# A hybrid attention block on eight cores: a buffer of its own for the fourth key segment, and rotary products and transposes ahead of the weighing of later segments

## The chip, the cores and the metric

The kernel runs on the 8 cores of one Trainium2 chip. Each core executes the same program on its own view of the sequence, and no core waits for another. The metric is device time in microseconds (us) of the slowest core. TensorE is written PE (its weight loads PEld), VectorE DVE, ScalarE ACT, GpSimd POOL, and SyncE SP; SP issues all the DMAs of the stage that is changed.

## The reference, cut to what matters

The block normalises x, projects it, runs three mixers (sliding-window attention with rotary embedding, an mLSTM, a stick-breaking attention), gates them, and projects back. The changed stage prepares two of the three: the queries and keys of the window, and the mLSTM's states.

```python
# window: queries and keys are normalised and rotated
q_a = _rope(_rmsnorm(_heads(qa, SWA_HEADS), q_norm_g))
k_a = _rope(_rmsnorm(_heads(ka, SWA_KV_HEADS), k_norm_g))
# _rope: concatenate([t1 * cos - t2 * sin, t2 * cos + t1 * sin])

# mLSTM: each stretch of keys gives a local state, the states are chained
c_loc = einsum('bhcl,bhcld,bhcle->bhcde', wexp, kc, vc)
n_loc = einsum('bhcl,bhcld->bhcd', wexp, kc)
c_new = a * c_st + bb * c_loc         # one step of the scan, n_new alike
```

The sequence has 4096 tokens of width 1024, everything is float32, the mLSTM has 4 heads of 96.

## The kernel before, in words

A core owns 4 of 32 tiles of 128 tokens, and sees the keys of all tiles before its own. Five stages follow one another, with a barrier of all engines between them: `project_view` (keys and values of all tiles, to HBM), `project_own` (the core's own queries and gates), `window_and_states`, `stick` (stick-breaking attention) and `local` (window attention, mLSTM output, output projection). Only `window_and_states` and its helper `Segments` are changed.

`Segments` holds keys (`km`, tile `r_km`) and values with ones (`v1`, tile `r_v`) of four stretches of the sequence, called segments 0 to 3; segment 0 has 7 tiles, each of the others 8. Segment 0 is loaded at the end of the stage before. The other three are loaded in this one, as two DMAs each (1536 KB of keys, 1552 KB of values). Before the change there were two pairs of buffers for the three: segment 3 went into the buffers of segment 1.

The stage does two jobs side by side.

- **States.** For each segment the keys are weighed by `cols` (one multiply for each of 4 heads, L1198 on DVE in `weigh_keys` for segments 0, 2 and 3, L1158 on POOL for segment 1), PE multiplies keys by values (`multiply_segment`, L1175, 32 matmuls into `r_dc_ps`, each standing as two records in the trace, so x64), and DVE chains the result into `k_snap` (`update_state`, L1208 for the first, L1205 with 4 instructions for each later one).
- **Rotary.** ACT squares (L1136), DVE sums (L1212), ACT makes the inverse root (L1139, L1141), DVE scales (L1215) and applies the gains (L1220, semaphore `scaled`). Then POOL makes the products with the sine (L1163, four instructions into `r_rot`, semaphore `rotated`), DVE those with the cosine (L1225, two instructions) and their sum (L1228, semaphore `roped_done`), and PE transposes the result (L1188, `r_turn_ps`), which ACT copies out (L1147 to L1150).

Every engine runs its instructions in the order in which they are written; nothing reorders them. So the place of a wait decides what stands behind it. SP's queue issues the constants, the segments, then `inputs.load_first`, which fetches the constants `i_hidden` and `i_ident` and the first two key blocks (`i_k_space`, `i_values`) of the next stage.

Of the kernel before, what the change touches and what calls it, by code (L numbers as in the profile page):

```python
# [13 lines left out]
ALU = mybir.AluOpType  # L14
# [6 lines left out]
P = 128  # L21
# [3 lines left out]
OWN = TILES // CORES  # L25
# [14 lines left out]
SEG = TILES // OWN  # L40

W_KM, W_VM, W_KS, W_VS, W_GATES = 384, 384, 256, 256, 8
VM_ONES = ML_HEADS * (ML_DIM + 1)
# [1006 lines left out]
class Segments:  # L1050
# [4 lines left out]
    def __init__(self, nc, ctx, A, h_own):  # L1055
        self.nc, self.A = nc, A

        count = len(self.tiles(0))
        free = h_own[:].rearrange("p k t -> p (k t)")
        at = count * W_KM  # L1060
        self.km = {0: free[:, 0:at].rearrange("p (c w) -> p c w", w=W_KM)}
        self.v1 = {0: free[:, at:at + count * VM_ONES].rearrange("p (c w) -> p c w", w=VM_ONES)}
        self.loaded = [ctx.enter_context(nc.semaphore(f"seg_in{b}")) for b in range(3)]

    @staticmethod
    def tiles(g):
        return range(max(g * SEG - 1, 0), (g + 1) * SEG - 1)

    def allocate(self, sb):
        for b in (1, 2):  # L1070
            self.km[b], self.v1[b] = sb(f"km{b}", [P, SEG, W_KM])[:], sb(f"v1_{b}", [P, SEG, VM_ONES])[:]
        self.km[3], self.v1[3] = self.km[1], self.v1[1]

    def load(self, queue, g):
        tiles, done = self.tiles(g), self.loaded[g if g < 3 else 1]
        queue.dma_start(self.km[g][:, 0:len(tiles), :], self.A["km"][:, tiles.start:tiles.stop, :]).then_inc(done, 16)
        queue.dma_start(self.v1[g][:, 0:len(tiles), :], self.A["tok"][:, tiles.start:tiles.stop, 0:VM_ONES]).then_inc(done, 16)

    def wait(self, engine, g):
        engine.wait_ge(self.loaded[g if g < 3 else 1], 32 * (2 if g == 3 else 1))  # L1080


def window_and_states(nc, A, own, cols, decay, snap, inputs, segments, moved):
# [5 lines left out]
    H, D, E = ML_HEADS, ML_DIM, ML_DIM + 1  # L1089
    with ExitStack() as ctx:  # L1090
        sb, ps, sem = allocator(nc, ctx, "r_")
# [20 lines left out]
        def angles(at, lo, hi):  # L1112
            _, count, heads, row = at
            return rope[:, row:row + count, lo:hi].unsqueeze(2).to_broadcast([P, count, heads, hi - lo])

        def keys_and_weights(g, h):
            tiles = segment(g)
            return (km[g][:, 0:len(tiles), h * D:(h + 1) * D],
                    cols[:, tiles.start:tiles.stop, 3 * H + h:3 * H + h + 1].to_broadcast([P, len(tiles), D]))

        with nc.Block() as block:
            @block.sync
            def _(sp):
                for dst, src in ((gain, "qk_norm_g"), (eps, "eps"), (ident, "ident"), (rope, "rope")):
                    sp.dma_start(dst[:], A[src]).then_inc(const_in, 16)
                segments.load(sp, 1)
                segments.load(sp, 2)
                sp.wait_ge(dc_done, 2)
                segments.load(sp, 3)
                inputs.load_first(sp)  # L1130
                sp.wait_ge(moved, 16 * 3)
# [20 lines left out]
            @block.gpsimd  # L1152
            def _(pool):

                segments.wait(pool, 1)
                for h in range(H):
                    k, w = keys_and_weights(1, h)
                    nc.gpsimd.tensor_tensor(k, k, w, ALU.mult).then_inc(kw_pool, 1)  # L1158
                pool.wait_ge(const_in, 64)
                pool.wait_ge(scaled, 3)  # L1160
                for at in PARTS:
                    for lo, hi in ((0, HH), (HH, 0)):
                        nc.gpsimd.tensor_tensor(part(rot, at)[:, :, :, lo:lo + HH], part(qk, at)[:, :, :, hi:hi + HH],  # L1163
                                                angles(at, HEAD + lo, HEAD + lo + HH), ALU.mult).then_inc(rotated, 1)

            @block.tensor
            def _(pe):
                def multiply_segment(g):
                    tiles = segment(g)
                    if g >= 2:  # L1170
                        pe.wait_ge(state_done, g - 1)
                    for h in range(H):
                        pe.wait_ge(*((kw_pool, h + 1) if g == 1 else (kw_done, max(g - 1, 0) * H + h + 1)))
                        for c in range(len(tiles)):
                            mm = nc.tensor.matmul(dc(g)[:, h, :], km[g][:, c, h * D:(h + 1) * D], v1[g][:, c, h * E:(h + 1) * E],  # L1175
                                                  start=(c == 0), stop=(c == len(tiles) - 1))
                    mm.then_inc(dc_done, 1)
                multiply_segment(0)
                multiply_segment(1)
                multiply_segment(2)  # L1180
                pe.wait_ge(const_in, 64)
                pe.wait_ge(roped_done, 1)
                for t in range(1 + OWN):
                    if t >= 2:
                        pe.wait_ge(kept, t - 1)
                    first, count = (OWN * 8, 2) if t == 0 else ((t - 1) * 8, 4)
                    for m in range(count):
                        mm = nc.tensor.transpose(turn_ps[:, t % 2, m * P:(m + 1) * P], roped[:, first + 2 * m:first + 2 * m + 2, :].rearrange("p h d -> p (h d)"), ident[:])  # L1188
                    mm.then_inc(turned, 1)
                multiply_segment(3)  # L1190

            @block.vector
            def _(dve):
                def weigh_keys(g):
                    segments.wait(dve, g)
                    for h in range(H):
                        k, w = keys_and_weights(g, h)
                        nc.vector.tensor_tensor(k, k, w, ALU.mult).then_inc(kw_done, 1)  # L1198

                def update_state(g):  # L1200
                    dve.wait_ge(dc_done, g + 1)
                    if g:
                        dve.wait_ge(state_done, g)
                        for h in range(H):
                            ins = nc.vector.scalar_tensor_tensor(out=snap[:, g, h, :], in0=snap[:, g - 1, h, :], scalar=decay[0:D, h, g:g + 1], in1=dc(g)[:, h, :],  # L1205
                                                                 op0=ALU.mult, op1=ALU.add)
                    else:
                        ins = nc.vector.tensor_copy(snap[:, 0], dc(0))  # L1208
                    ins.then_inc(state_done, 1)
# [8 lines left out]
                for x, g in ((part(qk, PARTS[0])[:, :, 0:SWA_HEADS, :], 0), (part(qk, PARTS[0])[:, :, SWA_HEADS:, :], 1), (part(qk, PARTS[1]), 1)):  # L1218
                    _, j, h, _ = x.shape
                    nc.vector.tensor_tensor(x, x, gain[:, g:g + 1, :].unsqueeze(2).to_broadcast([P, j, h, HEAD]), ALU.mult).then_inc(scaled, 1)  # L1220
                update_state(0)
                weigh_keys(2)
                dve.wait_ge(scaled, 3)
                for at in PARTS:
                    nc.vector.tensor_tensor(part(roped, at), part(qk, at), angles(at, 0, HEAD), ALU.mult).then_inc(cos_done, 1)  # L1225
                dve.wait_ge(cos_done, 2)
                dve.wait_ge(rotated, 4)
                nc.vector.tensor_tensor(roped[:], roped[:], rot[:], ALU.add).then_inc(roped_done, 1)  # L1228
                update_state(1)
                weigh_keys(3)  # L1230
                update_state(2)
# [451 lines left out]
```

## Time and profile before

| what | value |
|---|---|
| time, median of the 2 runs shown | 1041.91 us (1006.61 to 1077.22) |
| the profiled execution's own time | 1008.34 us |
| its span, slowest core (core 3) | 1006.6 us |
| spans of all cores | 984.0 to 1006.6 us |
| busy share of the span: PE, DVE, ACT, POOL | 87%, 57%, 40%, 4% |

The span is the time from the first to the last instruction of a core in the profiled execution. Times inside it are counted from its start. The two runs of the table are 1006.61 us and 1077.22 us, and the profiled execution is a third one.

### The profile page before, as it was taken

The page shows a single profiled execution, that of the slowest core. Times are in us where ns is not written, and L with a number is a line of the kernel's source. Part 1 is how long each engine was busy: PE and PEld are TensorE (multiplying, and loading weights), DVE is VectorE, ACT ScalarE, POOL GpSimd, SP SyncE. Part 2 cuts the span into 40 slices and gives each one's busy share as a digit, 9 for nine tenths or more (in the row PEclk, how much of TensorE's full clock was granted, in tenths as well). Part 3 has the DMA queues.
Part 4 walks back from the last instruction along what each step waited for, and adds up shares of the span by engine and source line. Part 5 has one row for each costly group of instructions (what it writes and reads, how often), then busy time and mean ns, then how long its engine had stood idle before and what let it go on. Part 6 is the DMA issues. An engine that isn't in the chain of part 4 may idle for free. (4 is left out here: it accounts for less than half of the span.)

```text
span 1006.6 us, 14982 instructions; the slowest of 8 cores (984.0 to 1006.6 us)
## 1 busy us (share of the span) xinstructions
PE 871.9 (87%) x6286; PEld 796.6 (79%) x6286; DVE 574.0 (57%) x752; ACT 400.2 (40%) x583; POOL 39.0 (4%) x80
## 2 busy tenths in 40 slices
PE   1788999999999999999989999956788888738766
PEld 1778999999999999999978888956566666636655
DVE  5366765556765555676335632044699999635231
ACT  3333424343433434343243353120577777614120
POOL 1000000000000000000000000005000000101000
PEclk9899999999999999999989999987899999959968
DMA  3522223223222242222332346048574450034511
GB/s 109 188 63 103 82 101 114 106 99 102 85 92 85 106 138 88 89 70 82 114 114 87 97 132 211 1 142 254 207 258 162 109 37 2 8 91 16 58 44 42
DMA packets 54532, 102.82 MB, mean 102 GB/s; under 512 B 9088, under 2 KB 36480, under 8 KB 51904
## 3 DMA queue, kind: packets, MB, share of 16 engines
q1 hardware_dynamic: 54464, 101.86, 34.0%
q8 instruction: 50, 0.82, 0.3%
q14 instruction: 18, 0.15, 0.1%
HBM read 69.27 MB, written 29.16 MB: 98 GB/s over the span
## 5 line engine op out<-in xcount | busy, mean ns | idle before, releaser
L347 PE MATMUL a_chan_ps<-a_h_hi,a_wc_hi 128*128 128x256 f32 x640 | 186.8, 292 | 11.1 <-DVE a_h_lo L141 8.5
L348 PE MATMUL a_chan_ps<-a_h_lo,a_wc_hi 128*128 128x256 f32 x640 | 182.5, 285 | 0.0
L349 PE MATMUL a_chan_ps<-a_h_hi,a_wc_lo 128*128 128x256 f32 x640 | 182.3, 285 | 0.0
L361 PE MATMUL a_tok_ps<-a_wt_hi,a_h_hi 128*128 128x264 f32 (+1 forms) x512 | 160.1, 313 | 8.3 <-DVE a_wt_lo L383 8.2
L362 PE MATMUL a_tok_ps<-a_wt_lo,a_h_hi 128*128 128x264 f32 (+1 forms) x512 | 159.1, 311 | 0.0
L363 PE MATMUL a_tok_ps<-a_wt_hi,a_h_lo 128*128 128x264 f32 (+1 forms) x512 | 159.1, 311 | 0.0
L347 PEld LDWEIGHTS a_chan_ps<-a_h_hi,a_wc_hi 128*128 128x128 f32 x640 | 124.3, 194 | 12.5 <-DVE a_h_lo L141 9.2
L348 PEld LDWEIGHTS a_chan_ps<-a_h_lo,a_wc_hi 128*128 128x128 f32 x640 | 124.3, 194 | 0.4
L349 PEld LDWEIGHTS a_chan_ps<-a_h_hi,a_wc_lo 128*128 128x128 f32 x640 | 124.1, 194 | 0.0
L361 PEld LDWEIGHTS a_tok_ps<-a_wt_hi,a_h_hi 128*128 128x128 f32 x512 | 97.1, 190 | 9.0 <-DVE a_wt_lo L383 8.7
L362 PEld LDWEIGHTS a_tok_ps<-a_wt_lo,a_h_hi 128*128 128x128 f32 x512 | 97.2, 190 | 0.0
L363 PEld LDWEIGHTS a_tok_ps<-a_wt_hi,a_h_lo 128*128 128x128 f32 x512 | 96.9, 189 | 0.0
L389 DVE COPY a_km_tok<-a_turn_ps 128x768 f32<-128x768 f32 x16 | 15.3, 957 | 141.8 <-PE a_turn_ps L375 141.8
L1042 DVE TENSOR_TENSOR_SCAN s_left<-s_stay,s_carry,s_zero 128x513 f32<-128x513 f32 x64 | 78.6, 1269 | 1.1 <-ACT s_stay L952 1.1
L96 DVE TENSOR_REDUCE a_col_sum<-a_squares 128x256 f32<-128x2048 f32 x16 | 60.9, 3808 | 25.3 <-ACT a_squares L89 25.3
L417 DVE SCALAR_TENSOR_TENSOR a_conv<-a_km_raw,a_cw,a_conv 128x256 f32<-128x256 f32 x144 | 69.8, 485 | 5.1
L996 PE MATMUL s_t_ps<-i_ident,s_a 128*128 128x128 f32 x320 | 45.6, 287 | 27.1 <-DVE s_a L1045 26.7
L996 PEld LDWEIGHTS s_t_ps<-i_ident,s_a 128*128 128x128 f32 x320 | 35.7, 145 | 37.3 <-DVE s_a L1045 37.1
L612 PE MATMUL b_acc<-b_h_hi,b_w_hi 128*128 128x512 f32 (+1 forms) x152 | 58.9, 388 | 4.8 <-DVE b_w_lo L620 4.8
L612 PE MATMUL b_acc<-b_h_lo,b_w_hi 128*128 128x512 f32 (+1 forms) x152 | 58.3, 383 | 0.0
L612 PE MATMUL b_acc<-b_h_hi,b_w_lo 128*128 128x512 f32 (+1 forms) x152 | 58.2, 384 | 0.0
L280 ACT ACTIVATE a_km_raw<-a_chan_ps 128x256 f32<-128x256 f32 x48 | 18.2, 386 | 92.6 <-PE a_chan_ps L349 92.6
(233 smaller groups left out, 1482.2 us busy)
## 6 DMA issues: line engine op xcount, KB each, us to landing
a_xt<-in_x_view SPq DMA_DIRECT2D x16, 1024.0 KB, 4.9
tok<-a_tok SPq DMA_DIRECT2D x16, 652.0 KB, 3.0
b_w_raw<-in_w_own SPq DMA_DIRECT2D x20, 512.0 KB, 3.6
i_k_space<-ks SPq DMA_DIRECT2D x16, 512.0 KB, 6.2
km<-a_km_tok SPq DMA_DIRECT2D x16, 384.0 KB, 2.7
r_v<-tok SPq DMA_DIRECT2D x3, 1552.0 KB, 16.6
r_km<-km SPq DMA_DIRECT2D x3, 1536.0 KB, 10.5
ks<-a_ks_hi SPq DMA_DIRECT2D x16, 256.0 KB, 2.7
```

The source lines that it names most:

```text
L96: self.nc.vector.tensor_reduce(self.col_sum[:], self.squares[:].rearrange("p k t -> p t k"), AX.X, ALU.add).then_inc(self.summed, 1)
L280: nc.scalar.activation(km_raw[g % 2][:, m, HALO:], chan_ps[:, (g * CHAN_BLOCKS + m) % 3, 0:GROUP], ACT.Copy).then_inc(km_kept, 1)
L347: nc.tensor.matmul(out, wc_hi[:, i, k, :], hi[:, k, :], start=(k == 0), stop=False)
L348: nc.tensor.matmul(out, wc_hi[:, i, k, :], lo[:, k, :], start=False, stop=False)
L349: mm = nc.tensor.matmul(out, wc_lo[:, i, k, :], hi[:, k, :], start=False, stop=(k == KC - 1))
L361: nc.tensor.matmul(out, hi[:, k, t], wt_hi[half][:, k, :], start=(k == 0), stop=False)
L362: nc.tensor.matmul(out, hi[:, k, t], wt_lo[half][:, k, :], start=False, stop=False)
L363: mm = nc.tensor.matmul(out, lo[:, k, t], wt_hi[half][:, k, :], start=False, stop=(k == KC - 1))
L417: nc.vector.scalar_tensor_tensor(out=conv[:, m, :], in0=src[:, m, tap:tap + GROUP], scalar=cw[:, m, tap:tap + 1], in1=conv[:, m, :], op0=A ...
L612: mm = nc.tensor.matmul(out, stationary, moving, start=(k == 0 and n == 0), stop=(k == KC - 1 and n == 2))
L996: mm = nc.tensor.transpose(t_ps[:, r, t, :], a[u % A_RING][:, r, t * P:(t + 1) * P], ident[:])
L1042: nc.vector.tensor_tensor_scan(l[:, r, ::-1], s[:, r, ::-1], zero[:].to_broadcast([P, W + 1]), start, ALU.mult, ALU.add).then_inc(scanned, 1)
```

## The change

The fourth segment gets buffers and a semaphore of its own, so that SP no longer waits for the products of segment 1 (`dc_done`) before it loads segment 3. On POOL the products with the sine stand ahead of the weighing of segment 1, where they stood behind it. On DVE the weighing of segment 2 stands behind the products with the cosine and their sum. On PE the transposes stand ahead of the multiplications of segments 1 and 2. The same instructions are executed on all engines. The lines behind the edits move up by two.

```diff
@@ class Segments @@
-        self.loaded = [ctx.enter_context(nc.semaphore(f"seg_in{b}")) for b in range(3)]
+        self.loaded = [ctx.enter_context(nc.semaphore(f"seg_in{g}")) for g in range(OWN)]
...
-        for b in (1, 2):
-            self.km[b], self.v1[b] = sb(f"km{b}", [P, SEG, W_KM])[:], sb(f"v1_{b}", [P, SEG, VM_ONES])[:]
-        self.km[3], self.v1[3] = self.km[1], self.v1[1]
+        for g in range(1, OWN):
+            self.km[g], self.v1[g] = sb(f"km{g}", [P, SEG, W_KM])[:], sb(f"v1_{g}", [P, SEG, VM_ONES])[:]
...
-        tiles, done = self.tiles(g), self.loaded[g if g < 3 else 1]
+        tiles, done = self.tiles(g), self.loaded[g]
...
-        engine.wait_ge(self.loaded[g if g < 3 else 1], 32 * (2 if g == 3 else 1))
+        engine.wait_ge(self.loaded[g], 32)
@@ window_and_states, sync @@
                 segments.load(sp, 2)
-                sp.wait_ge(dc_done, 2)
                 segments.load(sp, 3)
@@ gpsimd @@
-                segments.wait(pool, 1)
-                for h in range(H):
-                    k, w = keys_and_weights(1, h)
-                    nc.gpsimd.tensor_tensor(k, k, w, ALU.mult).then_inc(kw_pool, 1)
                 pool.wait_ge(const_in, 64)
                 pool.wait_ge(scaled, 3)
                 for at in PARTS:
...
+                segments.wait(pool, 1)
+                for h in range(H):
+                    k, w = keys_and_weights(1, h)
+                    nc.gpsimd.tensor_tensor(k, k, w, ALU.mult).then_inc(kw_pool, 1)
@@ tensor @@
                 multiply_segment(0)
-                multiply_segment(1)
-                multiply_segment(2)
...
+                multiply_segment(1)
+                multiply_segment(2)
                 multiply_segment(3)
@@ vector @@
                 update_state(0)
-                weigh_keys(2)
                 dve.wait_ge(scaled, 3)
...
                 nc.vector.tensor_tensor(roped[:], roped[:], rot[:], ALU.add).then_inc(roped_done, 1)
+                weigh_keys(2)
                 update_state(1)
                 weigh_keys(3)
                 update_state(2)
```

On PE, in the changed stage, the order before was this (`r_dc_ps` receives a segment's product, `r_turn_ps` the transposes):

```order
L1175 MATMUL r_dc_ps<-k_h_own 96x97 x28
L1175 MATMUL r_dc_ps<-r_v1_1,r_km1 96x97 x32
L1175 MATMUL r_dc_ps<-r_v1_2,r_km2 96x97 x32
L1188 MATMUL r_turn_ps<-r_ident,r_roped 128x128 x18
L1175 MATMUL r_dc_ps<-r_v1_1,r_km1 96x97 x32
```

And now it is this, at the same place:

```order
L1173 MATMUL r_dc_ps<-k_h_own 96x97 x28
L1184 MATMUL r_turn_ps<-r_ident,r_roped 128x128 x18
L1173 MATMUL r_dc_ps<-r_v1_1,r_km1 96x97 x32
L1173 MATMUL r_dc_ps<-r_v1_2,r_km2 96x97 x32
L1173 MATMUL r_dc_ps<-r_v1_3,r_km3 96x97 x32
```

The 18 transposes moved ahead of 64 matmuls, and the last segment's now read buffers of their own.

On POOL, in the changed stage, with the semaphores that each waits for, this is the difference:

```order
-L1158 TENSOR_TENSOR r_km1<-r_km1,k_cols 128x8x96 [waits seg_in1]
-L1158 TENSOR_TENSOR r_km1<-r_km1,k_cols 128x8x96 x3
-L1163 TENSOR_TENSOR r_rot<-k_qk,r_rope 128x32x32 [waits r_scaled,r_const_in]
-L1163 TENSOR_TENSOR r_rot<-k_qk,r_rope 128x32x32
-L1163 TENSOR_TENSOR r_rot<-k_qk,r_rope 128x4x32 x2
...
+L1157 TENSOR_TENSOR r_rot<-k_qk,r_rope 128x32x32 [waits r_scaled,r_const_in]
+L1157 TENSOR_TENSOR r_rot<-k_qk,r_rope 128x32x32
+L1157 TENSOR_TENSOR r_rot<-k_qk,r_rope 128x4x32 x2
+L1162 TENSOR_TENSOR r_km1<-r_km1,k_cols 128x8x96 [waits seg_in1]
+L1162 TENSOR_TENSOR r_km1<-r_km1,k_cols 128x8x96 x3
```

The sine products no longer stand behind the wait for segment 1's load.

On DVE, between the first state and the last two, the order before was this:

```order
L1208 COPY k_snap<-r_dc_ps 96x388
L1198 TENSOR_TENSOR r_km<-r_km,k_cols 128x8x96 x4
L1225 TENSOR_TENSOR r_roped<-k_qk,r_rope 128x2048
L1225 TENSOR_TENSOR r_roped<-k_qk,r_rope 128x256
L1228 TENSOR_TENSOR r_roped<-r_roped,r_rot 128x2304
L1205 SCALAR_TENSOR_TENSOR k_snap<-k_snap,k_decay,r_dc_ps 96x97 x4
```

And now it is this:

```order
L1206 COPY k_snap<-r_dc_ps 96x388
L1222 TENSOR_TENSOR r_roped<-k_qk,r_rope 128x2048
L1222 TENSOR_TENSOR r_roped<-k_qk,r_rope 128x256
L1225 TENSOR_TENSOR r_roped<-r_roped,r_rot 128x2304
L1196 TENSOR_TENSOR r_km<-r_km,k_cols 128x8x96 x4
L1203 SCALAR_TENSOR_TENSOR k_snap<-k_snap,k_decay,r_dc_ps 96x97 x4
```

The four multiplies of segment 2 moved behind the three rotary instructions.

## Rows read from the trace of the kernel before

**Rows 1.** Spans and mean granted TensorE clock of the cores

```profile
core 1: 1002.3 us, clock 0.952
...
core 3: 1006.6 us, clock 0.949
```

**Rows 2.** Core 3, 655 to 716 us, waits of SP's queue and PE: us, times, longest

```profile
SPq L1076 <- PE r_dc_ps L1175: 23.9, 1, 23.9
...
PE r_dc_ps L1175 <- POOL r_km L1158: 12.9, 1, 12.9
```

**Rows 3.** Core 3, timeline of DVE: start, duration, instructions, idle before and its end

```profile
664.22 3.17 DVE L1198 TENSOR_TENSOR k_h_own<-k_h_own,k_cols 128x672 f32<-128x672 f32 x4 [35.44 <-PEq L506]
...
674.47 2.69 DVE L1220 TENSOR_TENSOR k_qk<-k_qk,r_gain 128x1536 f32<-128x1536 f32 x3
677.08 0.55 DVE L1208 COPY k_snap<-r_dc_ps 96x388 f32<-96x388 f32 x1
690.93 6.38 DVE L1198 TENSOR_TENSOR r_km<-r_km,k_cols 128x768 f32<-128x768 f32 x4 [13.30 <-DMA r_v<-tok]
697.23 2.61 DVE L1225 TENSOR_TENSOR r_roped<-k_qk,r_rope 128x2048 f32<-128x2048 f32 x2
699.88 2.56 DVE L1228 TENSOR_TENSOR r_roped<-r_roped,r_rot 128x2304 f32<-128x2304 f32 x1
...
706.70 3.56 DVE L1198 TENSOR_TENSOR r_km<-r_km,k_cols 128x768 f32<-128x768 f32 x4 [3.36 <-DMA r_v<-tok]
...
713.49 0.99 DVE L1205 SCALAR_TENSOR_TENSOR k_snap<-k_snap,k_decay,r_dc_ps 96x97 f32<-96x97 f32 x4 [2.33 <-PE r_dc_ps L1175]
```

**Rows 4.** Core 3, timeline of POOL and of PE

```profile
683.09 5.81 POOL L1158 TENSOR_TENSOR r_km<-r_km,k_cols 128x768 f32<-128x768 f32 x4 [164.10 <-DMA r_v<-tok]
688.86 7.63 POOL L1163 TENSOR_TENSOR r_rot<-k_qk,r_rope 128x1024 f32<-128x1024 f32 x4
...
702.58 3.92 PE L1188 MATMUL r_turn_ps<-r_ident,r_roped 128*128 128x128 f32 x18 [3.16 <-DVE r_roped L1228]
707.80 5.65 PE L1175 MATMUL r_dc_ps<-r_v,r_km 128*96 128x97 f32 x64 [1.30 <-DVE r_km L1198]
714.95 0.73 PE L984 MATMUL s_z_ps<-i_k_space,k_qs_hi 64*128 64x512 f32 x4 [1.50 <-PEq L1121]
```

**Rows 5.** Core 3 at 689 and at 692 us: single instructions of POOL and DVE

```profile
688.86 2.34 POOL L1163 TENSOR_TENSOR r_rot<-k_qk,r_rope 128x1024 f32<-128x1024 f32 x1
...
691.16 3.08 POOL L1163 TENSOR_TENSOR r_rot<-k_qk,r_rope 128x1024 f32<-128x1024 f32 x1
691.94 3.11 DVE L1198 TENSOR_TENSOR r_km<-r_km,k_cols 128x768 f32<-128x768 f32 x1
```

**Rows 6.** Core 0 at 688 us: the same two lines, the short sine product

```profile
686.49 1.82 DVE L1198 TENSOR_TENSOR r_km<-r_km,k_cols 128x768 f32<-128x768 f32 x1 [12.75 <-DMA r_v<-tok]
...
687.45 1.17 POOL L1163 TENSOR_TENSOR r_rot<-k_qk,r_rope 128x128 f32<-128x128 f32 x1
```

**Rows 7.** Core 3, five stretches: length, busy PE, PEld, DVE, ACT, POOL; clock, DMA share, GB/s

```profile
684.00:689.80 5.80, 5.17 (x32) 5.17 (x33) 0.00 (x0) 0.00 (x0) 5.80 (x5) 0.50 0.94 358
689.80:694.10 4.30, 4.30 (x50) 4.14 (x49) 3.17 (x2) 0.00 (x0) 4.30 (x2) 1.00 0.05 13
694.10:706.20 12.10, 7.85 (x67) 7.07 (x66) 9.20 (x10) 2.35 (x7) 2.39 (x3) 0.89 0.96 278
706.20:714.50 8.30, 5.95 (x66) 5.51 (x64) 5.45 (x12) 0.66 (x2) 0.00 (x0) 0.96 0.99 360
```

**Rows 8.** Core 1, timeline: segment 3's product

```profile
707.46 7.27 PE L1175 MATMUL r_dc_ps<-r_v,r_km 128*96 128x97 f32 x64 [2.07 <-DVE r_km L1198]
```

**Rows 9.** Core 4, timeline: start of the stage, segment 3's landing, the last state

```profile
660.55 1.63 DVE L1198 TENSOR_TENSOR k_h_own<-k_h_own,k_cols 128x672 f32<-128x672 f32 x2 [35.59 <-PEq L506]
...
696.12 3.56 DVE L1198 TENSOR_TENSOR r_km<-r_km,k_cols 128x768 f32<-128x768 f32 x4 [0.93 <-DMA r_v<-tok]
...
702.92 0.99 DVE L1205 SCALAR_TENSOR_TENSOR k_snap<-k_snap,k_decay,r_dc_ps 96x97 f32<-96x97 f32 x4 [2.34 <-PE r_dc_ps L1175]
```

## The prediction

> **What bounds the kernel now.** I read the spans of the cores first, since the metric is the slowest core: core 3, at 1006.6 us, with core 1 next at 1002.3 [rows 1]. The cores don't wait for each other, so core 3 has to lose time, and only until core 1 is the slowest. The five stages are divided by barriers, and nothing but one stage is changed, so what counts is that stage's length on core 3: from its first DVE instruction at 664.22 us to the end of the last state update at 713.49 + 0.99 = 714.48 [rows 3], 50.3 us. The next stage's first matmul stands at 714.95, behind the barrier [rows 4].
>
> Next I read the waits in it. The longest are PE's 12.9 us for POOL's weighing of segment 1, and 23.9 us in which SP's queue holds back the load of segment 3 until segment 1 is multiplied [rows 2]. POOL itself waits for the load of segment 1, until 683.09, with the sine products queued behind [rows 4]; DVE waits 13.3 us for segment 2, until 690.93, with the cosine products queued behind [rows 3].
>
> Last the timeline, read backward from the end: the last update waits for segment 3's product (PE 707.80 + 5.65 = 713.45 [rows 4]), this for the weighing that starts at 706.70, and this for the load [rows 3]. So **the end hangs on the landing of segment 3**, plus 714.48 - 706.70 = 7.8 us. Beside it the rotary work is done by 706.5 (transposes 702.58 + 3.92 [rows 4]) and is nearly as late. What the edits may give is therefore small from the start: they shorten both legs, and the shorter stage is bounded by what neither shortens, the DMA volume and PE's work.
>
> **The edits, part by part.**
>
> *The load of segment 3.* The table of stretches shows the DMA engines at 13 GB/s from 689.80 to 694.10, and busy (share 0.94 to 0.99) on both sides [rows 7]. That hole is what the wait on SP costs: without it the transfer follows directly on segment 2's. It is 4.3 us, not the 23.9 us that SP's queue waited, because in the other 19.6 us the engines moved segments 1 and 2. So segment 3 lands at 706.70 - 4.3 = 702.4, and this leg would end at 702.4 + 7.8 = 710.2. The key blocks that SP queues behind it move up with it. At the rate of the stretch after it (360 against 278 GB/s [rows 7]) the 3.1 MB would take 3.3 us less; this is the optimistic end.
>
> *The rotary leg.* The sine and cosine products both wait for the gains, done at 674.47 + 2.69 = 677.16 [rows 3]. Now both engines start there. Do they run side by side? The rows say no. POOL's first long product takes 2.34 us alone; the second, 691.16 to 694.24, takes 3.08, and DVE's multiply from 691.94 takes 3.11 where the four of segment 3 take 3.56 together [rows 3, 5]. That is what taking turns would give: POOL held up until DVE's earlier multiply is over, DVE until POOL's is. The short sine product shows 1.17 us, but 0.3 of it lie behind the end of DVE's multiply at 688.31 (687.45 + 1.17 = 688.62 [rows 6]). I therefore add up the two engines' solo times: 2 x 2.34 + 2 x 0.3 on POOL and 2.61 on DVE, 7.9 us. So `rotated` is full at 677.2 + 7.9 = 685.1; with the short ones at their full 1.17 it is 686.8.
>
> The Trainium skill ("SBUF — State Buffer", section "SBUF: two separate sides") says that the port pair which VectorE shares with GpSimd is locked for a whole instruction and the loser blocks fully. Rows 5 agree with it, 3.11 us for a multiply of under 1 us; by a rule of shared bandwidth or of no contention the sine products would be over 2.6 us earlier, and the sum of this forecast would be 2.6 us lower.
>
> Then comes the sum L1228, 2.56 us [rows 3], and POOL has its four multiplies of segment 1 ready (5.81 us [rows 4]; landed at 683.09). POOL needs no signal for them, so I let the first, 5.81 / 4 = 1.45 us, go ahead: sum from 686.6 to 689.2. If DVE is first, 687.7. The transposes take 0.15 us to start and 3.92 [rows 3, 4]: 693.3. That leg, which ended at 706.5, is 13 us shorter.
>
> *What is late next: PE.* It now has nothing to do from the end of segment 0 to the sum, and then everything at once: transposes, and three segments in a row. A segment takes 5.65 us at full clock [rows 4]. The granted clock was 0.50 in 684.00 to 689.80, behind 13 us of idling, and 1.00 after it [rows 7]; core 1's third segment took 7.27 us with part of it at the low level [rows 8]. The transposes will be at the low level as they were; of segment 1 I take a part, 0.7 us between the bounds 0 and 7.27 - 5.65 = 1.6. Chain on PE: 693.3 + 0.7 + 3 x 5.6 (5.65 less the overlap of one tail) = 710.8, and the last update of 0.99 gives **711.8**. POOL's weighed heads (done by about 694.5, taking turns) and DVE's of segment 2 (landed 690.93, needed 699.6) are ready before PE asks for them; segment 3, in at 702.4, is weighed by 706.0, and PE reaches it at 705.2, at four heads in 5.6 us no faster than DVE's 0.96 us a head. If segment 2 lands some us later, because segment 3's packets now run beside its last ones, 4 us of slack cover it.
>
> *The moved weighing of segments 1 and 2* costs nothing by this; its cover is PE's own queue. The fourth pair of buffers and its semaphore add no instruction.
>
> **Sum.** Stage end 714.48 to 711.8, 2.7 us less, against the profiled execution's own 1008.34 us: **1005.6 us**. The two runs shown are 1006.61 and 1077.22, whose median of 1041.91 lies between them and belongs to neither; I stay with the profiled one. Core 1 ends its stage with a product at the low clock [rows 8] and would gain at least as much, so core 3 stays the slowest.
>
> **Rivals.**
>
> *A: the landing of segment 3 decides, and PE is no limit.* The sum goes first (-1.5 us) and segment 1 runs at full clock (-0.7): PE's end is 709.6. Then the load leg's 710.2 is the end, 1004.1 us; with the faster transfer 709.6, 1003.5. For it: which engine is first after `rotated` isn't visible. Against: POOL needs no semaphore there.
>
> *B: PE's chain eats all.* Short products at 1.17 (+1.7) and segment 1 wholly at the low clock (+0.9) give 714.4, 1008.3 us, no gain. For it: core 4 shows how short the stage can be with the old order, 702.92 + 0.99 - 660.55 = 43.4 us, because its third segment landed early, at 696.12 [rows 9]; my new chain takes 711.8 - 664.2 = 47.6 us, so core 4 should get slower by 3 to 4 us. The order helps only a core whose loads are late.
>
> *C, slower than before: POOL's four multiplies all go ahead of the sum.* Then the sum starts at 685.1 + 5.81 = 690.9, not 686.6, and the end is 716.1: 1010.0 us. It is slower than before from a sum that starts 2.7 us later than forecast, at 689.3. Against it: in rows 5 the two engines took turns, neither had two in a row while the other waited.
>
> *D: the wait on SP's queue was covered.* If the earlier request only spreads the same transfers and segment 3 still lands at 706.70, the end is 706.70 + 7.8 again, 1008.3 us. Against: the hole of 4.3 us at 13 GB/s.
>
> **How the numbers follow.** Forecast, 1004.5 to 1007: 0.5. A: 0.2. B or D, no change: 0.17. C: 0.08. The remaining 0.05 is for something that I don't see, such as a key block of the next stage landing too late. The bounds of the terms are 1003.5 and 1010.0; two undisturbed executions shown differ by 1.7 us (1006.61 and 1008.34), which I add below and above: 1001.5 to 1012. All of it lies within 2% (20 us), about what a measurement of this kernel can tell from no change, so "within 2%" gets 0.95, faster 0.02, slower 0.03.
>
> **What the profile after would show.** SP's queue without a wait for PE in this stage; no stretch near 13 GB/s before segment 3 is in, and its weighing possible from about 702. POOL's sine products from 677.2, the first at 2.3 us and DVE's first cosine product at more than 4 where it took 2.3; the sum at 686.6 give or take 1.5. PE idle until about 689, then busy without a gap of over 1 us for some 21 us, and the last update waiting for PE. A stage of 46.5 to 48 us on every core, late loads or not: shorter on core 3, longer on core 4. If DVE and POOL overlap freely, or PE waits again for a segment's load, the forecast is wrong by that.

## The result: slower by about 1%, and the profile after

The changed kernel takes 1016.88 us (median of 11 runs, 1014.48 to 1095.24), the kernel before beside it 1015.12 us (10 runs, 999.97 to 1088.19). Both medians contain executions in which one half of the chip ran at a lower clock, and all ratios and means from here on leave such executions out. The ratio is 1.0115, with a 95% interval from 1.0076 to 1.0153. So the change costs a little over 1%, some 11.5 us. That is within the 2% band, but beyond the forecast's range: 1005.6 us was forecast with 1012 as the upper end. The profiled execution took 1017.87 us against 1008.34.

The spans of the cores [rows 1 has two of them before]:

```profile
core 0: 1010.7 us, clock 0.947
...
core 3: 1016.1 us, clock 0.943
core 4: 1015.9 us, clock 0.941
...
core 6: 1000.9 us, clock 0.952
```

In the kernel before they lay between 984.0 and 1006.6 us, now between 1000.9 and 1016.1. So it is not one slow core: seven of the eight became slower, and core 6 alone did not (1001.6 before).

**The changed stage did what was forecast.** The waits of core 3 from 655 to 716 us, in the columns of rows 2 (us, times, longest):

```profile
PE r_turn_ps L1184 <- DVE r_roped L1225: 16.7, 1, 16.7
DVE k_snap L1203 <- PE r_dc_ps L1173: 6.1, 2, 3.4
...
DVE r_roped L1225 <- POOL r_rot L1157: 3.1, 1, 3.1
```

SP's wait of 23.9 us and PE's 12.9 us for POOL [rows 2] are gone; PE waits for the sum, and the last update for PE. SP issues the loads of segments 2 and 3 one behind the other, with no wait for a semaphore between them (the keys of each; the 14.41 us are the duration of the second issue itself):

```profile
668.19 1.51 SPq L1075 DMA_DIRECT2D r_km<-km  x1
...
670.53 14.41 SPq L1075 DMA_DIRECT2D r_km<-km  x1
```

DVE's timeline, which answers to rows 3:

```profile
665.49 3.16 DVE L1196 TENSOR_TENSOR k_h_own<-k_h_own,k_cols 128x672 f32<-128x672 f32 x4 [35.43 <-PEq L506]
...
678.93 4.74 DVE L1222 TENSOR_TENSOR r_roped<-k_qk,r_rope 128x2048 f32<-128x2048 f32 x2
686.77 3.75 DVE L1225 TENSOR_TENSOR r_roped<-r_roped,r_rot 128x2304 f32<-128x2304 f32 x1 [3.10 <-POOL r_rot L1157]
693.39 4.78 DVE L1196 TENSOR_TENSOR r_km<-r_km,k_cols 128x768 f32<-128x768 f32 x4 [2.87 <-DMA r_v<-tok]
...
703.91 3.57 DVE L1196 TENSOR_TENSOR r_km<-r_km,k_cols 128x768 f32<-128x768 f32 x4 [2.06 <-DMA r_v<-tok]
...
711.74 0.99 DVE L1203 SCALAR_TENSOR_TENSOR k_snap<-k_snap,k_decay,r_dc_ps 96x97 f32<-96x97 f32 x4 [3.37 <-PE r_dc_ps L1173]
```

POOL's, and then PE's, which answer to rows 4; between them POOL's first sine product by itself:

```profile
678.69 7.97 POOL L1157 TENSOR_TENSOR r_rot<-k_qk,r_rope 128x1024 f32<-128x1024 f32 x4 [159.65 <-DVE k_qk L1218]
686.63 8.12 POOL L1162 TENSOR_TENSOR r_km<-r_km,k_cols 128x768 f32<-128x768 f32 x4
```

```profile
678.69 4.69 POOL L1157 TENSOR_TENSOR r_rot<-k_qk,r_rope 128x1024 f32<-128x1024 f32 x1 [159.65 <-DVE k_qk L1218]
```

```profile
690.67 4.23 PE L1184 MATMUL r_turn_ps<-r_ident,r_roped 128*128 128x128 f32 x18 [16.67 <-DVE r_roped L1225]
694.69 17.01 PE L1173 MATMUL r_dc_ps<-r_v,r_km 128*96 128x97 f32 x192
```

The stage is 711.74 + 0.99 - 665.49 = 47.2 us long, 50.3 before [rows 3]. The stretches of rows 7 (PE, PEld, DVE, ACT, POOL busy; clock, DMA share, GB/s):

```profile
684.00:689.80 5.80, 0.00 (x0) 0.00 (x0) 3.03 (x1) 0.00 (x0) 5.80 (x5) 0.50 0.97 339
689.80:694.10 4.30, 3.43 (x16) 2.95 (x17) 1.43 (x2) 1.72 (x6) 4.30 (x3) 0.50 1.08 315
694.10:706.20 12.10, 12.10 (x134) 12.10 (x133) 7.35 (x11) 1.30 (x4) 0.65 (x1) 0.93 1.00 309
706.20:712.70 6.50, 5.50 (x65) 5.34 (x63) 3.13 (x10) 0.00 (x0) 0.00 (x0) 1.00 0.78 285
```

The hole at 13 GB/s [rows 7] is filled, 315 GB/s. Core 4, whose loads were early before [rows 9], now needs 707.78 + 0.99 - 662.28 = 46.5 us instead of 43.4:

```profile
662.28 3.17 DVE L1196 TENSOR_TENSOR k_h_own<-k_h_own,k_cols 128x672 f32<-128x672 f32 x4 [35.59 <-PEq L506]
...
707.78 0.99 DVE L1203 SCALAR_TENSOR_TENSOR k_snap<-k_snap,k_decay,r_dc_ps 96x97 f32<-96x97 f32 x4 [4.45 <-PE r_dc_ps L1173]
```

**The time went in code that nobody touched.** I cut each core's span at the changed stage's first DVE instruction, at its last state update, and at the first matmuls of `stick` and of `local`; medians over the eight cores, from the traces:

| us | until the stage | changed stage | `stick` | `local` | span |
|---|---|---|---|---|---|
| before | 663.9 | 47.1 | 157.2 | 128.4 | 997.2 |
| after | 663.1 | 46.6 | 161.5 | 138.8 | 1010.5 |

On core 3 alone: the stage starts 1.3 us later and is 3.0 shorter, `stick` is 2.1 longer (157.2 to 159.3), `local` 9.2 longer (134.4 to 143.6). Together that is 9.5 us before rounding, as much as the spans differ.

What waits longer in `local` shows in its waits, core 3 from 860 us, first before and then after:

```profile
POOL l_arg L1314 <- DMA l_wq<-rows: 51.4, 2, 35.8
...
POOL k_qk L1314 <- DMA j_wq<-rows: 21.9, 1, 21.9
...
PE l_num_ps L1433 <- DMA k_qk<-tok: 15.9, 1, 15.9
```

```profile
POOL l_arg L1312 <- DMA l_wq<-rows: 58.2, 2, 37.5
...
POOL k_qk L1312 <- DMA j_wq<-rows: 25.6, 1, 25.6
PE l_num_ps L1431 <- DMA k_qk<-tok: 22.9, 1, 22.9
...
PE l_num_ps L1431 <- POOL l_wq L1315: 13.0, 1, 13.0
```

and in the DMA issues (size, median us from issue to landing), before and after:

```profile
k_qk<-tok SPq DMA_DIRECT2D x1, 776.0 KB, 21.3
...
l_wq<-rows SPq DMA_DIRECT2D x2, 192.0 KB, 19.7
```

```profile
k_qk<-tok SPq DMA_DIRECT2D x1, 776.0 KB, 26.7
...
l_wq<-rows SPq DMA_DIRECT2D x2, 192.0 KB, 24.0
```

A small table in HBM, `rows`, is sent to the partitions here by a pair of loads for each of the core's four tiles: 4 of its rows to 128 partitions (`l_arg<-rows`) and 4 others to 96 (`l_wq<-rows`), where every partition reads the same 4 pieces of 512 bytes. The first pair is issued in `stick` (as `k_qk<-rows`, `j_wq<-rows`), the second at the start of `local`, the others later in it. `k_qk<-tok`, the mLSTM's values, stands behind the second pair in the queue, and PE can't begin the mLSTM outputs without it. The stretches of core 3 show what such a load looks like, before and then after, in the columns of rows 7:

```profile
884.00:889.00 5.00, 0.00 (x0) 0.00 (x0) 0.00 (x0) 0.74 (x1) 0.00 (x0) 0.54 0.16 23
889.00:894.00 5.00, 0.00 (x0) 0.00 (x0) 0.00 (x0) 0.00 (x0) 0.00 (x0) 0.50 0.36 62
894.00:899.00 5.00, 2.56 (x12) 2.59 (x13) 0.00 (x0) 0.00 (x0) 2.48 (x2) 0.50 0.89 335
```

```profile
879.00:884.00 5.00, 0.30 (x2) 0.00 (x0) 5.00 (x5) 5.00 (x17) 0.00 (x0) 0.95 0.22 22
884.00:889.00 5.00, 0.00 (x0) 0.00 (x0) 0.23 (x1) 0.94 (x1) 0.00 (x0) 0.50 0.16 20
889.00:894.00 5.00, 0.00 (x0) 0.00 (x0) 0.00 (x0) 0.00 (x0) 0.00 (x0) 0.50 0.20 20
894.00:899.00 5.00, 0.00 (x0) 0.00 (x0) 0.00 (x0) 0.00 (x0) 0.00 (x0) 0.50 0.40 61
```

While the rows come in, the DMA engines deliver 20 to 23 GB/s and PE idles. Then comes `k_qk<-tok`, at 335. Before, the slow part was over in the stretch from 889, after the change in that from 894, 5 us later.

`stick` loses its time at one place. Core 4 in the middle of a group of transposes, PE's timeline:

```profile
816.86 0.33 PE L996 MATMUL s_t_ps<-i_ident,s_a 128*128 128x128 f32 x1 [0.73 <-DVE s_a L1045]
822.47 1.65 PE L996 MATMUL s_t_ps<-i_ident,s_a 128*128 128x128 f32 x7 [5.28 <-issue]
```

PE stops for 5.28 us with no semaphore to wait for ("issue"). Stretches around it (same columns) and the instruction fetches between 815 and 822 us (packets, MB, share):

```profile
805.00:810.00 5.00, 3.60 (x35) 2.79 (x36) 4.90 (x5) 3.83 (x5) 0.18 (x1) 1.00 1.02 22
...
815.00:820.00 5.00, 1.45 (x19) 1.05 (x18) 4.79 (x5) 2.10 (x3) 0.37 (x2) 0.84 0.56 16
820.00:825.00 5.00, 2.53 (x11) 2.08 (x12) 0.51 (x1) 0.84 (x1) 0.00 (x0) 0.50 0.04 7
```

```profile
q8 instruction: 1, 0.02, 0.8%
```

The DMA engines are busy with the first pair of row loads at 16 to 22 GB/s, one 16 KB packet of instructions falls into this time, and PE goes on when the loads have drained. In the kernel before only core 2 showed such a stop of over 1 us (1.3 us), after the change all cores but core 7 did (2.3 to 5.3 us). The Trainium skill ("Runtime: NRT & Kernel Launch", section "Instruction fetch mechanics") says that a sequencer fetches its instructions in blocks of 16 KiB through a DMA queue of its own and that crossing such a boundary is mostly hidden. The size agrees with the packet here. If the stop is such a fetch, which the order of events suggests and no run tried by itself, then it isn't hidden on seven of eight cores.

So the question became: why do row loads, the same code in both kernels, land 7 us later (median of `l_wq<-rows`: 16.3 before, 23.1 after)?

### The profile page after: what moved, and what is told of

Its sections match the earlier page's. It is cut to its first block and busy times, and to the rows that moved or that the text cites. A ratio compares the mean times of both kernels' runs of the same rounds, so it can differ in the third digit from the quotient of the medians.

```text
span 1016.1 us, 14982 instructions; the slowest of 8 cores (1000.9 to 1016.1 us)
## 1 busy us (share of the span) xinstructions
PE 870.0 (86%) x6286; PEld 795.7 (78%) x6286; DVE 575.2 (57%) x752; ACT 400.1 (39%) x583; POOL 40.9 (4%) x80
## 5 line engine op out<-in xcount | busy, mean ns | idle before, releaser
L996 PE MATMUL s_t_ps<-i_ident,s_a 128*128 128x128 f32 x320 | 44.7, 283 | 30.3 <-DVE s_a L1045 27.6
L961 ACT ACTIVATE s_a_t<-s_t_ps 128x1024 f32<-128x1024 f32 x40 | 41.1, 1027 | 36.2 <-PE s_t_ps L996 36.1
## 6 DMA issues: line engine op xcount, KB each, us to landing
r_v<-tok SPq DMA_DIRECT2D x3, 1552.0 KB, 18.9
```

What stands on the lines that cost most here:

```text
L961: nc.scalar.activation(a_t[u % T_RING][:], t_ps[:], ACT.Copy).then_inc(a_t_done, 1)
L996: mm = nc.tensor.transpose(t_ps[:, r, t, :], a[u % A_RING][:, r, t * P:(t + 1) * P], ident[:])
```

## The experiments

Ratios are to the kernel before on the same chip, with the 95% interval; a landing is the time from issue to landing of the first `l_wq<-rows` in `local`, median of the cores.

**1. The kernel before once more.**

> The kernel before, unchanged, against itself. Three theories of the 12 us that the change cost in the stages behind its own (the changed stage came out as forecast, 47.2 us on core 3, but the broadcast loads of rows in the last stage landed 24.4 us after their issue instead of 19.8, and TensorE stood still once in the stick-breaking stage). Theory L, luck: how fast these broadcast loads are differs from one loading of a program to the next, whatever the kernel; then this run can come out anywhere from 0.99 to 1.01, and rows of local's first pair can land at 14 us or at 24 us. Theory B, the edits do it: 1.000 within 0.003.

1009.67 us, ratio 1.0028 [0.9989, 1.0068]; landing 16.8, `local` 127.7. A second profile of the same code shows the early landing again.

**2. Own buffers, no wait on SP, old order.**

```diff
-        self.km[3], self.v1[3] = self.km[1], self.v1[1]
+        for g in range(1, OWN):
+            self.km[g], self.v1[g] = sb(f"km{g}", [P, SEG, W_KM])[:], sb(f"v1_{g}", [P, SEG, VM_ONES])[:]
-                sp.wait_ge(dc_done, 2)
```

> Only the load edit: the fourth segment has its own buffers and semaphore and SP does not wait; the order on GpSimd, VectorE and TensorE is the old one. By the terms of the prediction segment 3 lands 3 to 4 us earlier on the cores where the load was late and the stage ends with it: stage of core 3 about 46 to 47 us. Theory B1 (the earlier and denser loads, or what they shift in allocation, cost the 12 us behind the stage): ratio 1.010. Theory B2 (the new order does): 0.996. Theory L: unrelated to the edit.

1013.65 us, ratio 1.0053 [1.0008, 1.0098]: about half of the loss, and between the two theories. Landing 19.8, `local` 132.2.

**3. New order, shared buffers and the wait kept.**

```diff
                 multiply_segment(0)
-                multiply_segment(1)
-                multiply_segment(2)
                 pe.wait_ge(const_in, 64)
...
                     mm.then_inc(turned, 1)
+                multiply_segment(1)
+                multiply_segment(2)
                 multiply_segment(3)
```

with the same moves of the changed kernel on POOL (the sine products first) and on DVE (`weigh_keys(2)` behind the sum).

> Only the order edits: sine products ahead of the weighing of segment 1, transposes ahead of the products of segments 1 and 2; the fourth segment still shares the buffers of segment 1 and SP waits for its product. Now that product ends some 7 to 8 us later than before (TensorE reaches it behind the transposes), so segment 3 is asked for at about 34 us from the stage's start and lands at about 46 to 48, and the stage takes 54 to 56 us instead of 50: plus 4 to 9 us in the stage. Theory B2: plus 12 more, ratio 1.017 to 1.02. Theory B1: 1.005 to 1.009.

1018.63 us (4 runs), ratio 1.0117 [1.0047, 1.0186], but by another way: the stage grew to 57.2 us (54 to 56 expected), since SP waits until segment 1 is multiplied, and that now comes after the transposes. Landing 18.1, `local` 131.1, not the 138.8 of the change.

**4. The changed kernel again**, on the same chip as 1 to 3.

> The changed kernel again. Theory B: 1.0115 again, local's first pair of rows loads lands at 22 to 24 us on most cores. Theory L: anywhere from 0.997 to 1.012.

1015.72 us, 1.0084 [1.005, 1.0117]; landing 22.4, `local` 138.3. The loss repeats. Neither edit alone makes `local` as long. The intervals of 2 and 4 overlap; that kernel 2 has only a part of the loss is seen more surely in its landing and its `local`.

**5 and 6. The rows held tile by tile**, in the changed kernel and in the one before. The 8 rows of a tile now lie in one piece, so a partition reads its 4 rows as 2048 bytes at once instead of 4 times 512 (in both loads of a pair). The writing takes 8 small DMAs instead of 2; that part of the edit is left out here, and the lines of the table's shape are cut.

```diff
-        rows = self.A["rows"][:, tile * P:(tile + 1) * P]
+        rows = self.A["rows"][tile]
...
-    ... ("rows", (2 * ML_HEADS, SEQ)), ...
+    ... ("rows", (TILES, 2 * ML_HEADS, P)), ...
```

> The changed kernel, with the row arrays held tile by tile in HBM, so that the heads of one tile are contiguous: each broadcast to 128 (or 96) partitions then reads 2048 bytes per partition in one piece, not 4 pieces of 512 bytes from one small place. Theory R (the loss of the change lies wholly in these broadcasts, whose pieces are served one after the other at about 20 GB/s): their landing falls from 22 us to under 12 us, TensorE's waits for k_qk<-tok and for l_wq in the last stage shrink by 10 us or more in sum, the standstill of TensorE in the stick-breaking stage goes, and the kernel is 15 to 30 us faster than before, equally for the changed and the unchanged order. Theory S (the last stage got slower for another reason): little of that, ratio still 1.00 or more.

> The kernel before with the same tile-by-tile row arrays. Theory R: with the broadcasts out of the way, what is left between this and the run above is the changed stage alone, whose length the prediction gave: the changed one 1 to 4 us faster on the slowest core. Theory S: the changed one is again some 10 us slower.

The changed kernel: 979.95 us, ratio 0.9724 [0.9665, 0.9782]. The one before: 984.45 us, 0.9771 [0.9729, 0.9812]. Landings 4.2 and 3.9, `local` 106.2 and 104.4, `stick` 157.2 in both, with no stop in it. I had expected both kernels to gain equally; the changed one gained more, as it had lost more. Core 3 of the changed one:

```profile
k_qk<-tok SPq DMA_DIRECT2D x1, 776.0 KB, 7.4
...
l_wq<-rows SPq DMA_DIRECT2D x2, 192.0 KB, 5.2
```

The loss hung on the row loads: where they are quick, it is gone. The changed kernel in this layout also beats both others, the kernel before by some 26 us.

**7. Own buffers, the wait on SP kept, old order**, and **8. one unused semaphore more.** Both ask whether the mere placing of memory or semaphores does it.

Kernel 7 has the edit of 2, but for its last line: `sp.wait_ge(dc_done, 2)` stays. Kernel 8:

```diff
-        self.loaded = [ctx.enter_context(nc.semaphore(f"seg_in{b}")) for b in range(3)]
+        self.loaded = [ctx.enter_context(nc.semaphore(f"seg_in{b}")) for b in range(4)]
```

> The kernel before with the fourth segment in buffers of its own, but SP still waits for the product of segment 1, and the order is the old one: only allocation (two more tensors, one more semaphore, the rotary tensors at higher addresses) differs, no time in the stage. Theory A (allocation slows the row broadcasts): they land as in the run with buffers only, 19 to 20 us as the median of the cores instead of 16 to 17, ratio 1.004 to 1.008. Theory T (the earlier, denser loads do it): 16 to 17 us, ratio 1.000.

> The kernel before with one more semaphore that nothing uses, so that every later semaphore has the next number. Theory A, if it is the numbering: as the run above. Otherwise 1.000 within 0.004 and broadcasts landing at 16 to 17 us.

1.0006 [0.9965, 1.0047] and 1.0021 [0.9983, 1.0059]; landings 15.9 and 15.5. Placing is not it. What the wait does in time is.

**What the eight traces have in common.** I had compared medians over the cores, and in kernel 2 these hid that four cores had landings as before and four as after. Sorted by neighbours (cores 0 and 1, 2 and 3, 4 and 5, 6 and 7) it is plain. For each pair, "apart" is the difference between the mates' starts of `local`, each counted from its own span's start:

| kernel | stage, median | us apart, four pairs | mean landing, the same pairs |
|---|---|---|---|
| before | 47.1 | 8.5, 6.4, 9.6, 9.5 | 16.5, 19.1, 14.8, 15.9 |
| 1 before again | 47.3 | 4.9, 9.3, 9.8, 8.7 | 20.9, 16.0, 15.0, 16.0 |
| 7 wait kept | 46.9 | 9.4, 9.8, 7.8, 9.8 | 15.4, 15.0, 16.8, 15.1 |
| 8 semaphore | 47.0 | 8.5, 10.2, 8.0, 9.4 | 16.3, 14.6, 16.6, 15.4 |
| 3 order | 57.2 | 7.7, 6.3, 3.5, 7.1 | 16.7, 18.5, 21.4, 17.5 |
| 2 buffers | 47.1 | 7.3, 2.9, 10.1, 2.7 | 17.3, 22.2, 14.9, 22.2 |
| after | 46.6 | 2.5, 1.1, 1.5, 5.1 | 23.0, 24.0, 23.5, 19.4 |
| 4 after again | 46.7 | 0.4, 3.6, 2.3, 5.7 | 24.1, 21.6, 23.0, 18.8 |

Over all 32 pairs the correlation of distance and landing is -0.99 (landing = 25.1 - 1.03 x distance), and with the length of `local` -0.97 (142.7 - 1.84 x distance). It looks as if two cores of a pair that send their row loads together slow each other down. That mates begin their spans together is an inference, the traces share no clock.

Every timed execution leaves the eight spans too. In 67 executions of kernels whose stage behaves as before (the kernel before itself, 1, 7 and 8; 268 pairs), the spans of mates differ by 11.2 us in the median, and pairs that end less than 6 us apart (50) need 1004.7 us on average, pairs 12 us or more apart (119) 991.0 us: **13.7 us between the same code apart and level** (level: under 6 us). Paired in other ways, such as 0 with 2 and 1 with 3, the same executions show 1.3 to 2.2 us: it is the neighbour that matters. In the 18 executions of the changed kernel (9 of the first measurement, 9 of experiment 4) the median difference is about 3.5 us, 67 of 72 pairs are level, their mean is 1009.6 us.

**9 and 10. The distance set by hand.** All of this is still correlation, and in it the changed stage and the distance go together. So the changed kernel gets a delay behind its stage: six gathers at the start of `stick`, on which PE's first matmul waits; which place each partition reads is an input of the core. In 9 the odd cores read one place, the even ones 128 places; in 10 all read one place.

```diff
+                for i in range(LAGS):
+                    nc.gpsimd.indirect_dma_start(lag[:, i, :], None, A["lag_from"], IndirectOffsetOnAxis(lag_at[:].bitcast(mybir.dt.uint32), axis=0)).then_inc(lag_in, 16)
...
+                pe.wait_ge(lag_in, 16 * LAGS)
                 scores(0)
...
+        "lag_at": np.where(core % 2, 0, np.arange(P) * P).astype(np.uint32).reshape(P, 1).view(f),
```

`LAGS` is 6; in kernel 10 the last line is 0 for every core.

> The changed kernel with a core-dependent delay at the start of the stick-breaking stage: six gathers of 64 KB each, for which TensorE waits once; on the odd cores all 128 partitions read the same 512 bytes, on the even cores 128 places 64 KB apart (the index of each partition is an input of the core). The stage of the change is untouched. Estimate: the six take about 19 us from one place (64 KB at the 20 GB/s of the row broadcasts are 3.3 us) and 6 to 12 us from many, so the odd core of a pair should begin its local stage some 8 us later than its mate. Theory P (the two cores of a pair slow each other's row broadcasts when they issue them together): with the mates 7 us or more apart, the first row load of the local stage lands in 14 to 18 us on each core, by the line through the 32 pairs measured so far (25.1 minus 1.03 per us of offset), and the local stage takes 123 to 130 us, as in the kernel before, though the changed stage stays at 46 to 48 us. Rival O (the late landing belongs to what the core itself did before, the offset only goes along with it): 20 to 24 us and 136 to 140 us, as in the changed kernel, whatever the offset.

> The control of the kernel with the delay on odd cores: the same six gathers, but every core reads them from one place, so both mates of a pair wait alike (about 19 us, or longer if mates slow each other here too). Theory P: mates stay 0 to 6 us apart, the first row load of the local stage lands in 19 to 25 us and the local stage takes 133 to 142 us, as in the changed kernel. Rival O says the same of this kernel; if it came out at 14 to 18 us and 123 to 130 us instead, the delay itself and not the offset would be what helps.

PE's wait for the gathers in kernel 9, core 1 and then core 2:

```profile
PE s_z_ps L988 <- DMA s_lag<-in_lag_from,s_lag_at: 20.8, 1, 20.8
```

```profile
PE s_z_ps L988 <- DMA s_lag<-in_lag_from,s_lag_at: 14.0, 1, 14.0
```

The odd cores of pairs 0-1 and 2-3 are held about 7 us longer (cores 0 and 3: 13.8 and 20.7), those of 4-5 and 6-7 by 3.3 and 5.5. In pairs 2-3 and 4-5 the odd core was the later one anyway, and they are driven 9.3 and 8.2 us apart; in pairs 0-1 and 6-7 the odd core had been ahead, and the delay closes the gap to 2.6 and 3.3 us. The issues of `k_qk<-tok` and of the row loads, cores 0 and 2:

```profile
k_qk<-tok SPq DMA_DIRECT2D x1, 776.0 KB, 26.0
...
l_wq<-rows SPq DMA_DIRECT2D x2, 192.0 KB, 23.7
```

```profile
k_qk<-tok SPq DMA_DIRECT2D x1, 776.0 KB, 18.5
...
l_wq<-rows SPq DMA_DIRECT2D x2, 192.0 KB, 14.5
```

| kernel 9, stage 46.7 | 0-1 | 2-3 | 4-5 | 6-7 |
|---|---|---|---|---|
| us apart | 2.6 | 9.3 | 8.2 | 3.3 |
| mean landing | 23.7 | 16.0 | 17.3 | 22.4 |
| mean length of `local` | 139.7 | 125.0 | 128.3 | 137.6 |
| PE's stop in `stick` | 3.4, 1.5 | none | none | 2.9, 3.4 |

One kernel, one execution, the changed stage at its new length on all cores, and `local` is as long as before on the pairs driven apart and as long as after on the others. Cores 1 and 3 were held equally long, 20.8 and 20.7 us, and their `local` took 138.9 and 127.8 us: they differ in how far the mate is. My estimates of the delay were off (the odd cores were held 3.3 to 7.0 us longer, not 8, and the even ones 14 us, not 6 to 12), and two pairs came out level where I had expected all apart; the rule between distance and landing held for each. In the control, 10, the pairs were 2.3 to 6.5 us apart with landings of 23.9, 20.4, 18.9 and 23.0. All eight pairs of 9 and 10 lie 0.5 to 1.3 us above the line of the first 32. Rival O, that the late landing belongs to what the core itself did, falls. PE's wait on core 1 of kernel 10, whose mate reads one place as well:

```profile
PE s_z_ps L988 <- DMA s_lag<-in_lag_from,s_lag_at: 27.2, 1, 27.2
```

PE waited 27.2 us for the gathers, and 20.8 with the mate reading elsewhere; over all cores that read one place it was 23.0 to 27.6 against 17.6 to 20.8. That is the collision once more, with another transfer. (Times of 9 and 10: 1032.56 and 1043.39 us, one execution each, with the delay in them.)

**11 and 12. Kernels 5 and 6 again**, in more executions, side by side.

> The changed kernel with the rows held tile by tile, so that each broadcast reads 2048 or 1536 bytes in one piece, measured once more beside its twin with the old stage, since the two intervals of the first measurement overlap. Theory P (the pair's collision at the row broadcasts was the whole loss): with these loads short the change is worth what the forecast of its stage said, 2.7 us less on the slowest core; so this kernel comes out at 0.990 to 0.999 of its twin, about 980 us against 984 us. Rival N (the change is worth nothing on the slowest core, the loss was all there was): 0.999 to 1.003 of its twin. Rival L (a loss of its own remains): over 1.003.

> The twin: the kernel before with the same layout of the rows. By all theories 0.973 to 0.981 of the kernel before, as in its first measurement; only its relation to the changed kernel in the same layout tells the theories apart. Theory P also says that the spans of mates no longer go with their distance: within 3 us between pairs under 6 us apart and pairs over 12 us apart, where the kernel before shows 13.7 us.

980.41 us, 0.9741 [0.9718, 0.9763], and 985.41 us, 0.9785 [0.9757, 0.9814]. With the first measurement there are 8 executions of the changed kernel in this layout, 979.0 to 980.7 us, and 10 of its twin, 980.6 to 986.0: means of 979.8 and 983.9, ratio 0.9958 give or take 0.0013 from their scatter (two chips pooled). Where the row loads don't collide, **the change gains 4.1 us**. And mates' distance no longer matters: in the twin, 972.6 us for pairs under 6 us apart (6 pairs), 973.4 for those of 12 or more (13).

## Why the prediction was wrong, by its own steps

- **The hole in the load, -4.3 us on its leg**: right. It is filled, and segment 3 no longer ends the stage. DVE's weighing, released by the load, starts at 703.91, 38.4 us after the stage's start; the forecast's 702.4 is 38.2 after its own.
- **POOL and DVE take turns**: right in the sum, wrong in who goes first. Sine and cosine products start together and take 686.66 - 678.69 = 8.0 us, forecast 7.9. But the forecast had POOL's first product at 2.3 us and DVE's first at over 4; it was POOL's that took 4.69, and DVE's took 2.28. In the sum the order cancels.
- **One multiply of POOL ahead of the sum**: right. The sum is issued at 686.77 and ends at 690.52, 25.0 us after the stage's start; forecast 689.2, also 25.0.
- **PE's chain is the new end**: right. Three segments in 17.0 us without a gap, forecast 0.7 + 3 x 5.6 = 17.5. Stage 47.2 us, forecast 47.6.
- **Every core at 46.5 to 48 us, late loads or not; core 4 longer by 3 to 4**: right in kind. It is 46.1 to 47.3 on all eight, and core 4 gained 3.1.
- **"The cores don't wait for each other, ... nothing but one stage is changed, so what counts is that stage's length on core 3"**: this is the step that failed. The cores wait for each other without a semaphore, at the row loads of later stages. The step that I had right, all cores alike, is the cause: before the change one core of each pair had its segment 3 early (43 to 46 us of stage) and the other late (48 to 51), and this kept the mates' row loads apart. In each pair the late one was also the one that had reached the stage 3 to 5 us behind its mate; together that makes the 6.4 to 9.6 us at the start of `local`. After the change the stages of mates differ by 0.3 to 1.2 us, and `stick`, where PE stops, takes the mate in front 1.8 to 2.8 us longer: of 2.6 to 6.1 us between mates at the start of the stage 1.1 to 5.1 are left at `local`. I priced core 4's 3 to 4 us at nothing because core 4 was not the slowest; but its lead kept its row loads away from core 5's, and was worth more to both than the stage's gain.
- **The range**: its 5% for "something that I don't see" was given to a late key block of the next stage. The unseen thing moved the median core by 13 us, and most of it came from a stage 157 us further on. None of the four rivals has it: A, a larger gain, B and D, no change, and C, a late sum at 1010.0, all stay inside the changed stage. The starting point isn't to blame: 1008.34 us lies some 4 us above the mean of the kernel before (1015.9 us for the changed one, divided by 1.0115), and a forecast from that mean would have missed by more.

Before the change, about one pair in five was level (50 of 268) and then set the kernel's time: 35 of the 67 executions had such a pair, the slowest core was in it in 33 of them, and they took 1010.2 us on average, the others 1004.6. After the change nearly all pairs are level. This fits the loss in the slowest core (11.5 us) being smaller than that in the median core (13 us).

The Trainium skill ("HBM Reference", section "Specifications (TRN2)") says that the two cores of a domain share its bandwidth, about 358 GB/s each when both stream, and that a DMA-bound change is to be measured with the pair active. The neighbours here do meet, in landings of 16 and 24 us. But a share of 358 GB/s would leave two loads at 20 GB/s each untouched; by that figure there is no loss at all. What the rows show is a limit that isn't the sum of bytes: the pair's 448 KB are in 15 to 24 us after issue in 512-byte pieces, and the same bytes in 2048-byte pieces after 4.

**What stays open**: what in the memory two such loads share; whether it is the larger piece, fewer reads of a place, or that the four pieces no longer lie 16 KB apart that cures it; why level pairs are slower after the change (1009.6 us) than level pairs before (1004.7). Closer pairs are part of that last point, but not all: under 3 us apart it is 1009.4 before (9 pairs) and 1011.3 after (27), from 3 to 6 us 1003.6 (41) and 1008.5 (40). The order of events around PE's stop, an instruction packet behind row loads, was read from the trace and went away with quick row loads, but wasn't tried by itself.

## What to carry over

A local gain is counted only when the transfers that follow have been looked at on the neighbouring core too: a change that makes all cores equally long also makes them send the same load at the same moment. Look first at any load that runs at a tenth of the usual rate, here a table of 8 rows read by 128 partitions in pieces of 512 bytes; making its pieces longer was worth some 22 us to the kernel before (ratios 0.9771 and 0.9785), and the change under study 4 us on top of that. And compare cores pair by pair, since a median over eight of them hid a split of four and four.

## What the hardware showed beside that

- 448 KB sent to all partitions from one small table in 512-byte pieces: about 20 GB/s while they come in; landed after 15 us with the mate's loads 9 to 10 us away, after 24 with the mate level.
- PE's wait for six gathers of 64 KB, all partitions reading one 512-byte place: 20.8 us, with the mate reading one place too 27.2; from 128 places 14.0.
- PE stopped for 5.3 us in the middle of 8 transposes, with no semaphore to wait for, until an instruction packet had come in behind the row loads. That it waited for this packet is read from the order of events, not tried.
- One POOL multiply of 1.48 us took 3.79 beside DVE's sum, and the sum 3.75 instead of 2.56: the turns of rows 5 again.
